# A hybrid layer's first units: x loaded first, modulation in five groups, seven units accumulated block by block, 28 unread products

**Profile.** The page is one execution under the profiler, slowest core; times in us unless marked ns, Lnnn a source line. Parts: engine busy times, 40 slices in busy tenths (PEclk is TensorE's granted clock), DMA queues, the critical chain, the costliest instruction groups (busy, mean ns, idle before and its releaser), DMA issues.

```text
span 846.6 us, 10887 instructions
## 1 busy us (share of the span) xinstructions
PE 819.2 (97%) x3714; PEld 682.4 (81%) x3714; DVE 459.7 (54%) x598; ACT 379.5 (45%) x530; POOL 19.8 (2%) x21
## 2 busy tenths in 40 slices
PE   3699999999999999999999999999999999999997
PEld 3578888888888888888888898888888888888885
DVE  5966776666676556555774664333333433333335
ACT  6337777666665444444343653222222322222233
POOL 2311000000000000000000000000000000000000
PEclk9699999999999999999999999999999999999999
DMA  9934333325068666666337034333332223233202
GB/s 306 316 107 107 106 105 105 105 81 180 25 190 237 180 188 197 198 194 178 124 125 224 14 87 125 99 99 99 99 99 90 89 95 100 99 99 99 99 0 99
DMA packets 136438, 109.42 MB, mean 129 GB/s; under 512 B 3925, under 2 KB 120801, under 8 KB 136417
## 3 DMA queue, kind: packets, MB, share of 16 engines
q1 hardware_dynamic: 136192, 109.10, 42.9%
q0 software_dynamic: 160, 0.04, 0.0%
q10 hardware_dynamic: 64, 0.02, 0.0%
HBM read 107.04 MB, written 2.10 MB: 129 GB/s over the span
## 4 chain that ended last, share of the span: by engine, by line
PE 93%; DVE 4%; ACT 1%; DMA 1%; issue 1%; SPq 0%; DVEq 0%; ACTq 0%
PE ps L330 31%; PE ps L331 31%; PE ps L332 31%; DVE mod L837 3%; DMA xs<-in_x_dram 1%; ACT junk L506 1%; PE ps L1265 0%; PE ps L1165 0%; DVE ht_lo L883 0%; DVE k_pos L818 0%; PE ps L1238 0%; PE ps L1237 0%; ACT xnt L531 0%; ACT ht_hi L533 0%; DVE xnt L859 0%
## 5 line engine op out<-in xcount | busy, mean ns | idle before, releaser
L788 DVE TENSOR_TENSOR w_lo<-raw,w_hi 128x1024 fp32r<-128x1024 f32 x131 | 160.2, 1224 | 63.4 <-ACT w_hi L493 56.7
L330 PE MATMUL ps<-ht_hi,w_hi 128*128 128x512 f32 x448 | 177.0, 395 | 3.0 <-DVE ht_lo L883 3.0
L331 PE MATMUL ps<-ht_lo,w_hi 128*128 128x512 f32 x448 | 176.5, 394 | 0.0
L332 PE MATMUL ps<-ht_hi,w_lo 128*128 128x512 f32 x448 | 176.0, 393 | 0.0
L493 ACT ACTIVATE w_hi<-raw 128x1024 fp32r<-128x1024 f32 x132 | 138.3, 1050 | 37.6 <-PE ps L332 31.2
L330 PE MATMUL ps<-h_hi,w_hi 128*128 128x512 f32 (+1 forms) x288 | 105.5, 366 | 0.0
L331 PE MATMUL ps<-h_lo,w_hi 128*128 128x512 f32 (+1 forms) x288 | 105.4, 366 | 0.0
L332 PE MATMUL ps<-h_hi,w_lo 128*128 128x512 f32 (+1 forms) x288 | 105.4, 366 | 0.0
L330 PEld LDWEIGHTS ps<-ht_hi,w_hi 128*128 128x128 f32 x448 | 85.3, 190 | 20.7 <-issue 3.0
L332 PEld LDWEIGHTS ps<-ht_hi,w_lo 128*128 128x128 f32 x448 | 85.3, 190 | 18.0
L330 PE MATMUL ps<-w_hi,hd_hi 128*128 128x512 f32 x256 | 99.7, 390 | 0.0
(11 more groups left out here) (181 smaller groups left out, 1012.3 us busy)
## 6 DMA issues: line engine op xcount, KB each, us to landing
raw<-in_w_in_dram SPq DMA_DIRECT2D x52, 512.0 KB, 4.8
modraw<-in_w_mod_dram SPq DMA_DIRECT2D x32, 512.0 KB, 4.2
raw<-in_w_mlp_up_dram SPq DMA_DIRECT2D x32, 512.0 KB, 4.1
raw<-in_w_mlp_down_dram SPq DMA_DIRECT2D x32, 512.0 KB, 3.3
mod_raw<-in_w_mod_dram SPq DMA_DIRECT2D x16, 512.0 KB, 6.6
xs<-in_x_dram SPq DMA_DIRECT2D x8, 512.0 KB, 6.3
raw<-in_w_a_out_dram SPq DMA_DIRECT2D x8, 512.0 KB, 5.3
raw<-in_w_b_out_dram SPq DMA_DIRECT2D x8, 512.0 KB, 5.7
```

The costliest lines, as they stand in the source:

```text
L330: nc.tensor.matmul(dst, l_hi, r_hi, start=first, stop=False)
L331: nc.tensor.matmul(dst, l_hi, r_lo, start=False, stop=False)
L332: return nc.tensor.matmul(dst, l_lo, r_hi, start=False, stop=last)
L788: V.tensor_tensor(w_lo[:, slot, :], raw[:, slot, :], f(w_hi[:, slot, :]), ALU.subtract).then_inc(w_lo_ready, 1)
```

**Old kernel.**

| | before |
|---|---|
| median of 3 runs | 849.9 us (848.84 to 850.04) |
| span of the profiled execution | 846.6 us |
| TensorE busy, share of the span | 819.2 us, 97% |
| VectorE, ACT, GpSimd busy | 459.7, 379.5, 19.8 us |
| granted TensorE clock, mean | 0.991 |
| DMA in the first two slices of 21 us | 306 and 316 GB/s |
| chain that ended last, by engine | TensorE 93%, VectorE 4%, ACT 1%, DMA 1% |

**Reference program.**

```python
def reference(x, c, w_mod, ...):                       # x 1x512x1024, f32 throughout
    mod = silu(c) @ w_mod + b_mod                      # w_mod 1024 x 6144
    sh_m, sc_m, gt_m, sh_f, sc_f, gt_f = split(mod, 6)
    h = rms_norm(x, g_pre_mix) * (1 + sc_m) + sh_m
    b_a, c_a, v_a, x_b, g_b, u_a, u_b = split(h @ w_in, 7)      # w_in 1024 x 7168
    y_a = b_a * causal_dwconv(c_a * v_a, conv_a_w, conv_a_b)    # 3 taps
    x_b = causal_dwconv(x_b, conv_b_w, conv_b_b)                # 4 taps
    y_b = rg_lru(x_b, w_gate_r, ...) * gelu(g_b)                # 8 heads of 128, linear scan over time
    m = sigmoid(u_a) * (y_a @ w_a_out) + sigmoid(u_b) * (y_b @ w_b_out)
    x = x + gt_m * rms_norm(m @ w_o, g_post_mix)
    h = rms_norm(x, g_pre_mlp) * (1 + sc_f) + sh_f
    return x + gt_f * rms_norm(square(relu(h @ w_up)) @ w_down, g_post_mlp)
```

**Change tried.** The sync queue loads x ahead of all modulation weights. The modulation columns come in five groups of blocks, (0), (1), (2, 3), (4, 5), (6, 7). The first group is not accumulated by VectorE: TensorE multiplies the raw weights with the columns of silu(c), 16 products of one column. The other four are accumulated by VectorE as before, from a ring of eight 4 KB buffers. The weights of the first units come one 128-row block at a time for eight units (heads 0 and 1), 512 KB each, and seven of the units are accumulated block by block in seven banks; the eighth (B of head 0) follows as a whole unit from the same loads. VectorE takes the low parts that GpSimd took. The softplus steps come after the head instead of between the accumulations. Ahead of the first product of block 0, 28 transposes of the identity are written to a bank that the first product overwrites; nobody reads them. The first two gate products use other banks and come after unit 7 and between the units of head 2. In the diff, blank lines and most removed lines are left out.

```diff
@@ -42,6 +42,9 @@
...
+    GROUPS = ((0,), (1,), (2, 3), (4, 5), (6, 7))
+    N_FIRST, W0_RING, WARM = 7, 4, 28
...
@@ -125,14 +128,16 @@
...
-        M0_BUFS = 3
-        mod0_raw = at("mod0_raw", [P, M0_BUFS, NB // 2, 2, 2 * P], O_YB)
+        M0_BUFS = 8
+        mod0_raw = [at(f"mod0_raw{b}", [P, KIB], off) for b, off in
+                    enumerate([O_YB + 4 * KIB * b for b in range(6)] + [O_MR, O_MR + 4 * KIB])]
...
-        raw0 = at("raw0", [P, RING, D], O_YA)
-        w0_hi = at("w0_hi", [P, RING, D], O_XS, f32r)
-        w0_lo = at("w0_lo", [P, RING, D], O_MB, f32r)
+        raw0 = at("raw0", [P, NB, 4 * 2 * P], O_YA)
+        w0_hi = at("w0_hi", [P, W0_RING, N_FIRST * P], O_XS, f32r)
+        w0_lo = at("w0_lo", [P, W0_RING, N_FIRST * P], O_MB, f32r)
...
@@ -316,9 +330,41 @@
...
+        CHUNKS = [(g, m, 4 // len(ks)) for g, ks in enumerate(GROUPS) for m in range(0, NB, 4 // len(ks))]
+        CHUNK_OF = {(g, m + i): c for c, (g, m, num) in enumerate(CHUNKS) for i in range(num)}
+        def chunk_view(c):
+            g, m, num = CHUNKS[c]
+            return mod0_raw[c % M0_BUFS][:, :].rearrange("p (m a n) -> p m a n", m=num, a=2)
+        def acc_count(g, m):
+            return NB * (g - 1) + m + 1
+        def col0_count(g):
+            return sum(1 + len(ks) for ks in GROUPS[:g + 1])
+        FIRST_BANK = ((0, 1, 2, 7), (6, 4, 5, 3))
+        FIRST_DONE = ((1, 2, 3, 8), (4, 5, 6, 7))
+        FIRST_UNITS = ((0, 5, 0), (1, 1, 0), (2, 3, 0), (0, 6, 1), (1, 2, 1), (2, 4, 1), (3, 0, 1))
+        def bank(n, j):
+            return FIRST_BANK[n][j] if isinstance(n, int) else j
+        def done(n, j):
+            return FIRST_DONE[n][j] if isinstance(n, int) else 4 * n + j + 1
...
@@ -355,48 +401,57 @@
                 sp_eng.dma_start(graw[:, 0, :], w_gate_r[0, ds(n, 1)].rearrange("a p j -> p (a j)")).then_inc(graw_in, 16)
                 sp_eng.dma_start(graw[:, 1, :], w_gate_i[0, ds(n, 1)].rearrange("a p j -> p (a j)")).then_inc(graw_in, 16)
...
+            def load_mod0(c):
+                g, m, num = CHUNKS[c]
+                if c >= M0_BUFS:
+                    g0, m0, num0 = CHUNKS[c - M0_BUFS]
+                    if g0 == 0:
+                        sp_eng.wait_ge(mod0_sum, 1)
+                    else:
+                        sp_eng.wait_ge(mod0_acc, acc_count(g0, m0 + num0 - 1))
+                ks = GROUPS[g]
                 for a in range(2):
...
+                    sp_eng.dma_start(chunk_view(c)[:, :, a, :],
+                                     w_mod_v[:, m:m + num, a * D + ks[0] * P:a * D + (ks[-1] + 1) * P]).then_inc(mod0_in[c % M0_BUFS], 16)
+            def load_mod0_group(g):
+                for c, chunk in enumerate(CHUNKS):
+                    if chunk[0] == g:
+                        load_mod0(c)
+            def load_first_units(g):
+                for k in GROUPS[g]:
+                    src = w_in_v[:, k, 0:4 * D].rearrange("p (j n) -> p j n", j=4)
+                    sp_eng.dma_start(raw0[:, k, :].rearrange("p (j n) -> p j n", j=4),
+                                     src[:, :, 0:2 * P]).then_inc(raw0_in[g], 16)
             for t in range(TB):
                 sp_eng.dma_start(xs[:, t, :], x_v[:, t, :]).then_inc(xr_in[t], 16)
...
+                if t == 1:
                     load_vectors(sp_eng, vectors[1::3], vec_in)
...
+            load_mod0_group(0)
+            load_first_units(0)
+            load_first_units(1)
+            load_mod0_group(1)
+            load_first_units(2)
+            load_mod0_group(2)
+            load_first_units(3)
+            load_mod0_group(3)
+            load_mod0_group(4)
+            load_first_units(4)
+            def load_mix(n):
                 for j, col in enumerate((COL_XB, COL_C, COL_V, COL_B)):
                     load_unit(4 * n + j, j, w_in_v[:, :, ds(col + n * P, P)])
...
+                    if j == 0 and not isinstance(n, int):
                         load_gates(n - 1)
+            load_mix(2)
...
@@ -456,24 +511,11 @@
...
-            for q in range(NB // 2):
-                pool.wait_ge(w0_hi_ready, q + 1)
-                cs = slice(2 * q * P, 2 * (q + 1) * P)
-                nc.gpsimd.tensor_tensor(w0_lo[:, :, cs], raw0[:, :, cs], w0_hi[:, :, cs].bitcast(f32),
-                                        ALU.subtract).then_inc(w0_lo_ready, 1)
-                if q == 0:
-                    pool.wait_ge(w_hi_ready, split_count(RING))
-                    nc.gpsimd.tensor_tensor(w_lo[:, 0, :], raw[:, 0, :], w_hi[:, 0, :].bitcast(f32),
-                                            ALU.subtract).then_inc(w_lo_ready, 1)
-            pool.wait_ge(mod0_sum, NB // 2)
+            pool.wait_ge(mod0_sum, len(GROUPS))
             nc.gpsimd.memset(xbp[:, 0:KB - 1], 0.0).then_inc(const_ready, 1)
             nc.gpsimd.memset(cvp[:, 0:KA - 1], 0.0).then_inc(const_ready, 1)
...
@@ -506,40 +548,42 @@
...
+            def first_units_hi(g):
+                ks = GROUPS[g]
+                if ks[0] >= W0_RING:
+                    act.wait_ge(kblock_done, ks[-1] - W0_RING + 1)
+                act.wait_ge(raw0_in[g], 16 * len(ks))
+                slot = ks[0] % W0_RING
+                A(w0_hi[:, slot:slot + len(ks), :], raw0[:, ks[0]:ks[-1] + 1, P:], ACT.Copy).then_inc(w0_hi_ready, 1)
+            def modulate(k, g):
+                act.wait_ge(col0_ready, col0_count(g))
                 A(xnt[:, k, :], xnt[:, k, :], ACT.Identity, scale=s_mix[:, k:k + 1], bias=mcol[:, k:k + 1]).then_inc(h_f32, 1)
                 act.wait_ge(h_f32, k + 1)
                 A(ht_hi[:, k, :], xnt[:, k, :], ACT.Copy).then_inc(h_hi, 1)
+            act.wait_ge(x_tr, NB)
+            for k in (NB - 1, 0, 2, 4):
+                A(xnt[:, k, :], ps[:, k, :], ACT.Copy).then_inc(xnt_ready, 1)
                 if k == 0:
...
+                    first_units_hi(0)
+            act.wait_ge(xnt_ready, 4)
+            modulate(0, 0)
+            first_units_hi(1)
+            act.wait_ge(xnt_ready_dve, 4)
+            modulate(1, 1)
+            for g in (2, 3):
+                first_units_hi(g)
+                for k in GROUPS[g]:
+                    modulate(k, g)
+            modulate(6, 4)
+            first_units_hi(4)
+            modulate(7, 4)
+            A(w_hi[:, 3, :].rearrange("p (k n) -> p k n", k=NB), raw0[:, :, 0:P], ACT.Copy).then_inc(w_hi_ready, 1)
+            split_hi(2 * RING, 0)
+            act.wait_ge(sp_step, 1)
+            A(sp[:, 1, :], sp[:, 0, :], ACT.Exp).then_inc(sp_act, 1)
...
@@ -820,25 +867,40 @@
...
+            def accumulate(g, blocks):
+                ks = GROUPS[g]
+                acc = mod0[:, :, ks[0] * P:(ks[-1] + 1) * P]
+                for m in blocks:
+                    c = CHUNK_OF[g, m]
+                    part = chunk_view(c)[:, m - CHUNKS[c][1], :, :]
+                    if m == CHUNKS[c][1]:
+                        dve.wait_ge(mod0_in[c % M0_BUFS], 32 * (c // M0_BUFS + 1))
+                    if m == 0:
                         V.tensor_scalar(acc, part, c_act[:, 0:1], None, ALU.mult).then_inc(mod0_acc, 1)
                     else:
...
+                        dve.wait_ge(mod0_acc, acc_count(g, m - 1))
+                        V.scalar_tensor_tensor(acc, part, c_act[:, m:m + 1], acc, ALU.mult, ALU.add).then_inc(mod0_acc, 1)
+            def modulation_columns(g):
+                dve.wait_ge(mod0_sum, g + 1)
+                k0, k1 = GROUPS[g][0], GROUPS[g][-1] + 1
+                V.tensor_tensor(mcol[:, k0:k1], ps[:, B_T1, k0:k1], cols[:, C_BS + k0:C_BS + k1], ALU.add).then_inc(col0_ready, 1)
+                for k in GROUPS[g]:
+                    V.scalar_tensor_tensor(s_mix[:, k:k + 1], ps[:, B_T1, NB + k:NB + k + 1], cols[:, C_BC + k:C_BC + k + 1],
+                                           cols[:, C_GX + k:C_GX + k + 1], ALU.add, ALU.mult).then_inc(col0_ready, 1)
+            def first_units_lo(g):
+                ks = GROUPS[g]
+                slot = ks[0] % W0_RING
+                dve.wait_ge(w0_hi_ready, g + 1)
+                V.tensor_tensor(w0_lo[:, slot:slot + len(ks), :], raw0[:, ks[0]:ks[-1] + 1, P:],
+                                f(w0_hi[:, slot:slot + len(ks), :]), ALU.subtract).then_inc(w0_lo_ready, 1)
+            def input_lo(k):
+                dve.wait_ge(h_hi, k + 1)
+                V.tensor_tensor(ht_lo[:, k, :], xnt[:, k, :], f(ht_hi[:, k, :]), ALU.subtract).then_inc(h_lo, 1)
             dve.wait_ge(cols_sum, 1)
             V.tensor_copy(cols[:, 0:NCOL], ps[:, B_T1, 0:NCOL]).then_inc(cols_ready, 1)
             dve.wait_ge(cols_ready, 1)
...
@@ -850,39 +912,43 @@
...
             dve.wait_ge(x_tr, NB)
...
+            for k in (1, 3, 5, 6):
+                V.tensor_copy(xnt[:, k, :], ps[:, k, :]).then_inc(xnt_ready_dve, 1)
             dve.wait_ge(cols_ready, 2)
...
+            first_units_lo(0)
+            modulation_columns(0)
+            input_lo(0)
+            first_units_lo(1)
+            accumulate(1, range(NB))
```

(176 more changed lines are left out.)

82 lines of the change are left out of this document (2 added, 80 removed).

**Forecast.** TensorE is never idle from 60 us on, so only the head can gain: 849.9 us, less 4.7 there, plus 1 at the second gate products, gives 846. Predicted 845.8 us, range 840.5 to 851.5.

**Outcome.** The kernel now needs 0.68% more time.

The changed kernel takes 854.66 us (median; 854.33 to 856.79) against 849.37 us for the kernel before (four executions each; 848.39 to 850.04 before): a ratio of 1.0068, 95% interval 1.0053 to 1.0083. It is slower by about 5.3 us; faster was forecast. The profiled execution of 854.33 us has a span of 852.4 us, 5.8 us more than before.

A forecast was written before the change was run, and what follows sets the result against it.

The forecast's parts named there:

- two mixes in a row: Behind the head: ACT and VectorE asked for recurrences close together, giving back about 1 us at the second pair of gate products.
- the seventh unit ends near 71 us: In the head: seven units done near 71 us instead of 75.7 us, 4.7 us early, with VectorE's waits included.
- first product at 22 us: Start of the head: x loads earlier; sixteen raw columns and 28 transposes take some back, so TensorE's first product starts at 22 us.
- 37.3 of products: TensorE in the head: seven units are 168 products, taking 37.3 us.
- 4.2 of columns: TensorE in the head: 32 columns, taking 4.2 us.
- 6.5 of waits: TensorE in the head: VectorE's serial chain gives waits of about 1, 1, 2.5 and 2 us before blocks 1, 2 and 6.
- the clock did not stay full: TensorE in the head: shorter waits and the transposes should keep the full clock, against 0.66 between 30 and 40 us before.
- Loading x first: Loads in the head: x no longer lies behind 1 MB of modulation weights, about 3 us at 306 GB/s.
- VectorE takes on the weights' low parts: VectorE in the head: low parts cost 8.6 us; 28 accumulation steps fall from 972 ns to 0.75 us, returning 6.2 us.
- The strongest other side: 2.5 us waits drop the clock for two blocks, 4.7 us apiece; second gates stall 4 us: 856 us; slower given 0.18.

**Why the prediction was wrong.**

The main cause of the slower time is that the new order puts the first gate products behind all eight units of heads 0 and 1, so that the serial work of ACT and VectorE on the recurrence of head 0 and the mixing of head 1 (15.8 us in the trace) has only two units of TensorE, 10.9 us, to hide behind. TensorE waits 4.8 us ahead of the second gate products, and the products behind the wait run at half clock, some 2.5 us more. Shown twice: with the same work reordered on ACT and VectorE so that the chain is shorter (11.4 us), and nothing else changed, the kernel took 848.99 us instead of 854.66; and with the gate products moved to that late place in the old kernel, one line, it took 857.75 us instead of 849.30. There the same chain held up the first unit of head 2, for 5.9 us.

The forecast was 845.8 us, a gain of 4.7 us in the head and a loss of 1 us behind it (which gives 846.2). By the profiles the head gained 1.7 us and 7.5 us were lost behind it. Of the 9.5 us between the two, 6.5 lie in the loss and 3.0 in the head.

Point by point:

- That two mixes in a row give back about 1 us at the second pair of gate products is the step that failed. The place was right, the size was 7.5 us: 5 us of wait and 2.5 of clock. No sum stood behind the 1 us. The trace of the kernel before allows one: 14.8 us from the end of the first pair to the low part that the second pair needs, against 10.9 us of the two units that the change leaves between them, is 3.9 us of wait, four times the forecast and near the 4.8 measured. The half clock behind it was not in the sum either.
- That the seventh unit ends near 71 us, 4.7 us early, had the direction right and not the size. Its last product starts at 74.1 us, 1.7 us ahead of the old count. The forecast's own terms (first product at 22 us, 37.3 of products, 4.2 of columns, 6.5 of waits) add up to 70.0. Measured, the first product came at 24.30 us, the waits were 4.7 us, the products 38.1 (0.227 us each, not 0.222) and the columns 3.5, and the clock did not stay full: from about 37 to 44 us thirteen products ran at 0.43 us, some 2.6 us more. About 1 us is not accounted for.
- The late first product cost little by itself. The low part of block 0 was there at 22.4 us and the 28 transposes ran to 24.55, but after nine products TensorE waited for VectorE's accumulation until 27.66 us; without the transposes the first product came at 23.44 us, and product 168 still started at 74.3 us.
- Loading x first brought less than it could. ACT reads x from 4.0 us on, 4.2 us earlier than before, but the transposes of x start at 10.11 instead of 12.14 us: VectorE scales x only behind its copy of the small vectors, whose last load lands at 7.84 us.
- Even 1.7 us is not what the new head gains as a rule. In five profiled executions with the same head and transposes, product 198 started at 80.9, 81.4, 82.0, 83.7 and 83.7 us, 82.3 in the mean; with the old head it was 82.6 and 82.9. The two late ones were late before the first product: the 32 transposes of x took 6.5 us instead of 5.2 to 5.8, and the clock fell at 19.5 us, instead of 20.2 to 21.5, among the raw one-column products, which took 5.1 to 5.2 us instead of 3.7. A small gain of the head fits the run with the shorter chain: a ratio of 0.9998 to the kernel before.
- That VectorE takes on the weights' low parts, 8.6 us, and gets 6.2 us back because its accumulation steps no longer run beside GpSimd, was right in size: the steps fell from 972 to 750 ns in the mean, and the 7,168 columns of low parts took 8.2 us.
- The strongest other side was that the clock drops for two blocks, 4.7 us apiece, and the second gate products stall 4 us, 856 us in all. Its stall was the right mechanism, put among the unlikely cases; the measured wait was 4.8 us. That 856 lies near the measured 854.66 is luck: its terms add up to more, and the clock in the head cost 2.6 us, not 9.4.

Moving the second gate products one unit back, with the loop's moved too, took 853.01 us: the wait on the gate operand went, and 3.0 us came back where the first unit of head 3 waits for ACT to copy a bank. That copy ends 9.0 us behind the second gate products, and only one unit, 5.4 us, then stood between. In these runs only the shorter chain brought the time back. An earlier first pair was not tried with the new head; in the kernel before, the first pair stands behind the second unit of head 1, six units ahead of the first unit of head 3, where the changed kernel has four.

The half clock behind the wait was separated by filling the wait with 20 unread 512-column products: the second gate products started no earlier, the products behind them ran at full clock, and the kernel took 852.86 us, 1.8 us less. The rows show 0.427 us from product to product at half clock and 0.227 at full. The Trainium skill, "TensorE: Matmul & The Clock Gate", section "Wait — 56ns, not 53.3ns?", has 426.7 and 215.7 ns for 512 columns; the trace agrees with the first, and its full-clock products are 11 ns longer.

**What to carry over.**

When units are accumulated together, as the seven were here, their consumers become ready together: sum the serial chain of the other engines between two of TensorE's dependent products, table loads included, and compare it with the TensorE work that stands between them. A gain in the head is kept only if no later stage relied on the old spacing; here the second gate products had a reserve of 1.5 us in the kernel before (low part ready at 86.7, used at 88.25 us). Where a chain is too long, reorder the engines that form it before moving the product that waits: here moving the product shifted the wait to the next bank.

**What the runs showed of the hardware.**

The granted clock fell while TensorE was busy by the profile, and it rose again among transposes. Windows of the changed kernel, in which one-column products run up to 19.6 us, then the 28 transposes, and the first product starts at 24.30 us:
```profile
19.00:20.00 1.00, 1.00 (x11) 1.00 (x12) 0.19 (x2) 0.00 (x0) 0.00 (x0) 1.00 1.10 348
20.00:21.00 1.00, 1.00 (x8) 1.00 (x7) 0.09 (x1) 0.81 (x1) 0.00 (x0) 0.57 1.08 345
21.00:22.00 1.00, 1.00 (x7) 1.00 (x6) 0.31 (x1) 0.97 (x2) 0.00 (x0) 0.50 1.10 349
22.00:23.00 1.00, 1.00 (x6) 1.00 (x5) 0.85 (x2) 0.50 (x1) 0.00 (x0) 0.50 1.10 350
23.00:24.00 1.00, 1.00 (x9) 1.00 (x8) 0.96 (x3) 0.00 (x0) 0.00 (x0) 0.72 1.09 348
24.00:25.00 1.00, 1.00 (x9) 0.91 (x7) 0.93 (x3) 0.00 (x0) 0.00 (x0) 1.00 1.09 346
```
The clock went to its lower level, 1.2 GHz, behind 3.7 us of one-column products and half a microsecond of transposes, and back to 2.4 GHz at about 23.6 us, with nothing but transposes running. The other four profiled executions with this head show the same: the clock rose at 24.1, 24.9, 26.3 and 26.3 us, each time among the transposes and ahead of the first 512-column product (24.7, 25.2, 27.4 and 27.3 us). The Trainium skill, "TensorE: Matmul & The Clock Gate", "Part 4: PE-mode transpose", says that the full clock does not engage for transpose-mode products. The fall does not speak against it; the five rises do, unless these products, which the trace lists as plain matmuls with `ident`, do not run in that mode, which it does not show. The clock that the transposes brought back fell again at 37 to 40 us in all five, so they gained little; 20 ordinary products in the later wait held the clock through it.

ACT's table loads take 1.28 us each, and the next activation follows at once (load at 83.56, sigmoid at 84.86 us). Two of them are 2.6 of the chain's 15.8 us.

VectorE's 512-column accumulation steps in the kernel before took 0.75 us, but 2.83 and 2.87 us (starts 23.54 and 28.05 us) where GpSimd took a low part at the same time (23.40 and 28.01 us). After the change, with that work on VectorE, no step took over 0.76 us.
